# Fused two-layer token-mixer kernel: 104 units of modulation weights taken from rounded matmuls on TensorE to multiply-and-sum instructions on VectorE

## The edit

Three groups of four units per layer stay on TensorE, all in the gaps at the layer norms. The other 104 units are stored transposed: the partition is the output column and the 1024 free elements are the inputs. They leave the ring and are neither rounded nor split. Each is loaded into one of four new buffers (`mrow`) by the same queue, placed between the loads of the ordinary units. ScalarE and VectorE make SiLU of the two conditioning rows, copied to all partitions, in PSUM banks 4 to 7, once for layer 0's first feed-forward, once for its second and once for layer 1's first. VectorE then takes two instructions per unit, one for each row, that multiply 1024 elements with the PSUM row and sum them into a column of `modr`.

VectorE does 20 of these units in each layer's first gate-and-up stage, 20 (layer 0) and 24 (layer 1) in the down projection after it, and 20 in layer 0's second gate-and-up stage. The layer norm's running sums move from banks 6 and 7 to 2 and 3.

```diff
@@ -57,7 +57,7 @@
 U_FFN = U_GU + U_DOWN
-U_F1 = U_FFN + U_MOD1
+U_F1 = U_FFN + 4
 
@@ -72,49 +72,69 @@
 
-def weave(firsts, mods):
-
-    seq, firsts = [], list(firsts)
-    for n, b in enumerate(mods):
-        k = len(firsts) // (len(mods) - n)
-        mine, firsts = firsts[:k], firsts[k:]
-        lead, last = mine[:-1], mine[-1:]
-        for m in range(4):
-            seq += lead[(m * len(lead) + 3) // 4:((m + 1) * len(lead) + 3) // 4]
-            seq.append(("mod", b, m))
-        seq += last + [("turn", b, 0)]
-    return seq + firsts
-
-
 ITEMS = (U_MOD // 4, (U_MOD - U_MOD0) // 4)
+PE_ITEMS = [(0, 6, n - 1) for n in ITEMS]
+ROW_BLOCKS = [[4 * b + m for b in range(ITEMS[l]) if b not in PE_ITEMS[l] for m in range(4)] for l in range(L)]
+NM = 4
+N_F1 = (20, 20)
+N_DOWN = (20, 24)
+N_F2 = (20, 0)
+
+
+def row_units():
+
+    made, n = [], 0
+    for l in range(L):
+        gu = {f: 1 + (f in (8, 14)) for f in range(4, NF)}
+        down = [(N_DOWN[l] - 1 - b) // 7 + 1 for b in range(7)]
+        plan = []
+        for f, k in gu.items():
+            plan += [("f1", f, 2 * f + 1)] * k
+        for b, k in enumerate(down):
+            plan += [("down", b, U_GU + 3 * b + 2)] * k
+        assert len(plan) == N_F1[l] + N_DOWN[l]
+        if N_F2[l]:
+            for f, k in gu.items():
+                plan += [("f2", f, 2 * f + 1)] * k
+        assert len(plan) == len(ROW_BLOCKS[l])
+        for (phase, at_, unit), u in zip(plan, ROW_BLOCKS[l]):
+            made.append((n, l, phase, at_, unit, u))
+            n += 1
+    return made
+
+
+ROW_UNITS = row_units()
+
+
+def rows_until(l, phase):
+
+    order = ("f1", "down", "f2")
+    return sum(1 for r in ROW_UNITS if (r[1], order.index(r[2])) <= (l, order.index(phase)))
 
     first = parts_of("gu", 0, 4)
-    gap, rest = mods(0), weave(parts_of("gu", 4, U_GU), range(1, 6))
-    hg, n0, nm, si, sp, n2 = (((7,), (8, 9)), (10,), (11,), (12,), (13, 14, 15), (16,)) if l < L - 1 else (
-        ((7,), ()), (8,), (9,), (10,), (11, 12), ())
+    gap, rest = mods(0), parts_of("gu", 4, U_GU)
     return {
         "f1": (first + gap if l == 0 else gap[:3] + first + gap[3:]) + rest[:1] + [("turn", 0, 0)] + rest[1:],
-        "hd": mods(6)[:3] + parts_of("gr", 0, 2) + parts_of("hf", 0, 2) + mods(6)[3:]
-        + parts_of("hf", 2, 3) + [("turn", 6, 0)] + parts_of("hf", 3, 8) + parts_of("hq", 0, 4)
+        "hd": mods(1)[:3] + parts_of("gr", 0, 2) + parts_of("hf", 0, 2) + mods(1)[3:]
+        + parts_of("hf", 2, 3) + [("turn", 1, 0)] + parts_of("hf", 3, 8) + parts_of("hq", 0, 4)
         + parts_of("hi", 0, 1) + parts_of("hg", 0, 1),
-        "hg": weave(parts_of("mv", 0, 1) + parts_of("mo", 0, 1), hg[0]) + weave(
-            parts_of("mq", 0, 4) + parts_of("mk", 0, 1), hg[1]) + parts_of("mk", 1, 4),
-        "n0": parts_of("bg", 0, 1) + weave(parts_of("bg", 1, 2), n0),
+        "hg": parts_of("mv", 0, 1) + parts_of("mo", 0, 1) + parts_of("mq", 0, 4) + parts_of("mk", 0, 4),
+        "n0": parts_of("bg", 0, 2),
         "ml": [(n, b, 0) for n, b in (("xbc", 0), ("bg", 2), ("xbc", 1), ("bg", 3), ("xbc", 2), ("bg", 4),
                                       ("xbc", 3), ("bg", 5), ("xbc", 4), ("xbc", 5))],
-        "nm": weave(parts_of("mz", 0, 1), nm),
-        "si": weave(parts_of("bg", 6, 12), si),
-        "sp": weave(parts_of("bg", 12, 21), sp),
-        "n2": weave(parts_of("bg", 21, 24), n2),
-        "f2": mods(ITEMS[l] - 1) + [("turn", ITEMS[l] - 1, 0)],
+        "nm": parts_of("mz", 0, 1),
+        "si": parts_of("bg", 6, 12),
+        "sp": parts_of("bg", 12, 21),
+        "n2": parts_of("bg", 21, 24),
+        "f2": mods(2) + [("turn", 2, 0)],
     }
 SEQ = [sequence(l) for l in range(L)]
-SLOTS = {"hg": (10,) * 15 + (8,) * 3, "n0": (40, 72, 10, 6), "ml": (1,) * 8, "nm": (4, 1, 1), "si": (1,) * 6,
+SLOTS = {"hg": (10,) * 15 + (8,) * 3, "n0": (40, 40, 10, 6), "ml": (1,) * 8, "nm": (4, 1, 1), "si": (1,) * 6,
          "sp": (1,) * 16, "n2": (6, 1, 1)}
@@ -223,6 +243,9 @@
         modrows = (modrow, at("modrow_b", [P, MIX], e0 - 2 * 1536 - 2 * 1536 - 2 * 1536)[0])
+        made, e9 = region(e0, *[(f"mrow{i}", [P, D]) for i in range(NM)], ("cnd", [P, 2, D]), ("mprod", [P, D]))
+        mrow, cnd, mprod = made[:NM], made[NM], made[NM + 1]
+        assert e9 <= 229376
         (pos, hmask_in), _ = region(arena, ("pos", [P, KC, NL_TOK]), ("hmask_in", [P, 2, len(LEVELS), P // 2]))
@@ -419,10 +446,8 @@
                 return WIDE[name]
-            if name in ("mod", "turn") and (phase == "hd" or phase == "f1" and b == 0):
+            if name in ("mod", "turn"):
                 return (6,)
-            if name in ("mod", "turn"):
-                return (2 if phase == "hg" and b in (8, 9) else MOD_BANK[phase],)
             two = GATE_BANKS[phase] if name == "bg" else BANKS[name]
@@ -577,12 +602,42 @@
 
-                stream(UF1, U_GU + U_MOD1, lambda k: ins["w_f1"][l, k])
-                stream(UD1, U_DOWN, lambda k: ins["w_down"][l, 0, k])
+                def unit_of(k, src):
+                    w = width(l, k)
+                    sp.wait_ge(w_used, glob(l, k + 1))
+                    sp.dma_start(raw[in_set(k)][:, 0:w], src[:, 0:w]).then_inc(raw_loaded[in_set(k)], 16)
+
+                def row_block(n):
+                    if n >= NM:
+                        sp.wait_ge(row_used, n - NM + 1)
+                    sp.dma_start(mrow[n % NM][:, :], ins["w_row"][n]).then_inc(row_loaded[n % NM], 16)
+
+                def beside(phases, last):
+                    for k in range(last + 1):
+                        yield k, [n for n, l_, phase, _, unit, _ in ROW_UNITS
+                                  if l_ == l and phase in phases and min(unit + 3, last) == k]
+
+                for k, rows_ in beside(("f1", "down"), U_FFN - 1):
+                    if k < U_GU:
+                        for u in range(5) if k == 0 else (k + 4,):
+                            unit_of(UF1 + u, ins["w_f1"][l, u])
+                    else:
+                        unit_of(UD1 + k - U_GU, ins["w_down"][l, 0, k - U_GU])
+                    for n in rows_:
+                        row_block(n)
                 stream(UM, my().U_IN, lambda k: ins["w_in"][sum(U_IN[:l]) + k])
                 stream(UM + my().U_IN + U_BR, U_OUT, lambda k: ins["w_out"][l, k])
-                stream(my().UF2, U_GU + 4, lambda k: ins["w_f2"][l, k])
+                if N_F2[l]:
+                    for k, rows_ in beside(("f2",), U_GU - 1):
+                        for u in range(5) if k == 0 else (k + 4,):
+                            unit_of(my().UF2 + u, ins["w_f2"][l, u])
+                        if k == 6:
+                            sp.dma_start(cnd[:, :, :], ins["cond_rows"]).then_inc(cnd_loaded, 16)
+                        for n in rows_:
+                            row_block(n)
+                else:
+                    stream(my().UF2, U_GU + 4, lambda k: ins["w_f2"][l, k])
                 stream(my().UD2, U_DOWN, lambda k: ins["w_down"][l, 1, k])
@@ -693,6 +748,8 @@
 
+                if j == 0 or j == 2 and N_F2[l]:
+                    pe.wait_ge(row_used, rows_until(l, "down" if j == 0 else "f2"))
                 gap(0)
@@ -1153,6 +1209,7 @@
 
+            act.dma_start(cnd[:, :, :], ins["cond_rows"]).then_inc(cnd_loaded, 16)
             act.wait_ge(cond_loaded, 16 * 4)
@@ -1220,6 +1277,15 @@
 
+            def conditioned(n, first, turn_):
+
+                act.wait_ge(evac, my().first_evac["turn", turn_] + 1 + passed(evac))
+                if first:
+                    act.wait_ge(cnd_loaded, 16 * first)
+                for i in range(2):
+                    af(banks8[:, 4 + 2 * i:6 + 2 * i, :].rearrange("p a b -> p (a b)"), cnd[:, i, :], ACT.Tanh,
+                       scale=0.5).then_inc(cnd_t, 1)
+
             def ffn(l, j, u0):
@@ -1240,6 +1306,8 @@
                         if ends:
                             gate_out(l, item)
+                        if what == "turn":
+                            conditioned(2 * l, 1 if l == 0 else 0, 0)
                 else:
                     (gap, part, _), (gap_turn, _, _) = my().parts["f2"][3:]
@@ -1250,6 +1318,8 @@
                     gate_out(l, gap_turn)
+                    if N_F2[l]:
+                        conditioned(1, 2, 2)
                     each_unit(act, u0 + 9, U_GU - 12, at_gate)
@@ -1363,8 +1433,9 @@
                 elif what == "turn":
+                    at_ = 4 * PE_ITEMS[now["l"]][b]
                     body = lambda n, bank: act.copy(
-                        modr[:, 4 * b:4 * b + 4, :].rearrange("p a b -> p (a b)"), bank[:, 0:8])
+                        modr[:, at_:at_ + 4, :].rearrange("p a b -> p (a b)"), bank[:, 0:8])
                 elif what == "mq":
@@ -1679,6 +1750,33 @@
 
+            def conditioned(n):
+
+                for i in range(2):
+                    dve.wait_ge(cnd_t, 2 * n + i + 1)
+                    bank = banks8[:, 4 + 2 * i:6 + 2 * i, :].rearrange("p a b -> p (a b)")
```

(97 more changed lines are left out.)

## The computation

```python
mod_ctx = jnp.einsum('d,lde->le', jax.nn.silu(c_ctx), w_mod) + b_mod          # w_mod: (2, 1024, 9 * 1024)
mod_lat = jnp.einsum('bd,lde->lbe', jax.nn.silu(c), w_mod) + b_mod[:, None]

def _layer(x, mod, p, states):
    sh1, sc1, g1, sh2, sc2, g2, sh3, sc3, g3 = jnp.split(mod, N_MOD, axis=-1)
    x = _layernorm(ALPHA * x + 0.5 * g1 * _swiglu(_modulate(x, sh1, sc1), ...), ...)
    y, new_states = _token_mixer(_modulate(x, sh2, sc2), p, states)
    x = _layernorm(ALPHA * x + g2 * y, ...)
    x = _layernorm(ALPHA * x + 0.5 * g3 * _swiglu(_modulate(x, sh3, sc3), ...), ...)
    return x, new_states
```

## The kernel as it stood

| | |
|---|---|
| median of 3 runs | 2514.19 us (2502.11 to 2517.63) |
| the profiled execution, span | 2502.2 us |
| PE (TensorE matmul) busy | 2350.6 us, 94% |
| PEld (weight load) busy | 2177.1 us, 87% |
| DVE (VectorE) busy | 1170.4 us, 47% |
| ACT (ScalarE) busy | 998.8 us, 40% |
| POOL (GpSimd) busy | 1432.5 us, 57% |
| matmuls of modulation units (line 639) | 576, in 144 units |
| moved by DMA | 322.88 MB, 129 GB/s |
| granted TensorE clock, mean | 0.975 |

### One profiled run, no edit

How to read it: one execution, slowest core, us unless ns; L and a number is a source line. 1 busy time by engine, 2 the same in 40 slices (tenths; PEclk the granted TensorE clock), 3 DMA queues, 4 the chain that set the end, 5 groups by cost and what they waited for, 6 DMA issues and landing times.

```text
span 2502.2 us, 35186 instructions
## 1 busy us (share of the span) xinstructions
PE 2350.6 (94%) x13306; PEld 2177.1 (87%) x13306; DVE 1170.4 (47%) x1730; ACT 998.8 (40%) x1512; POOL 1432.5 (57%) x604
## 2 busy tenths in 40 slices
PE   5999998999989998999999999999998998999997
PEld 2899998889877888999989999887988778989997
DVE  4343317475563366544234342383647436654422
ACT  5434336322544543532254333543243444352322
POOL 4777655545455665655548775464443656555552
PEclk8999999999999999999999999999999999999998
DMA  6444433333334333333335443342232433333332
GB/s 245 160 160 160 146 124 135 113 104 123 114 123 133 127 129 123 121 126 124 123 123 171 162 169 125 116 142 99 86 117 85 151 113 103 113 133 127 125 116 72
DMA packets 95590, 322.88 MB, mean 129 GB/s; under 512 B 11104, under 2 KB 17504, under 8 KB 95200
## 3 DMA queue, kind: packets, MB, share of 16 engines
q1 hardware_dynamic: 88128, 312.02, 36.4%
q10 hardware_dynamic: 7328, 8.97, 1.1%
HBM read 316.75 MB, written 4.20 MB: 128 GB/s over the span
## 4 chain that ended last, share of the span: by engine, by line
PE 46%; issue 23%; POOL 22%; DVE 5%; ACT 2%; DMA 1%; POOLq 0%; SPq 0%; ACTq 0%; DVEq 0%
POOL wlo L597 22%; PE ps L630 11%; PE ps L632 10%; PE ps L631 10%; PE ps L639 2%; PE ps L831 1%; PE ps L779 1%; PE ps L780 1%; PE ps L781 1%; PE ps L1065 1%; PE ps L1066 1%; PE ps L1067 1%; PE ps L646 1%; ACT whi L1141 1%; PE ps L915 1%
## 5 line engine op out<-in xcount | busy, mean ns | idle before, releaser
L597 POOL TENSOR_TENSOR wlo<-raw,whi 128x1024 fp32r<-128x1024 f32 (+2 forms) x600 | 1432.3, 2400 | 1032.2 <-ACT whi L1141 1007.5
L1141 ACT CAST whi<-raw 128x1024 fp32r<-128x1024 f32 (+1 forms) x600 | 617.7, 1038 | 890.8 <-DMA raw<-in_w_f 422.7
L630 PE MATMUL ps<-h_hi,whi 128*128 128x384 f32 x2176 | 746.4, 343 | 13.6 <-POOL wlo L597 6.8
L632 PE MATMUL ps<-h_hi,wlo 128*128 128x384 f32 x2176 | 734.3, 337 | 0.0
L631 PE MATMUL ps<-h_lo,whi 128*128 128x384 f32 x2176 | 734.1, 337 | 0.0
L630 PEld LDWEIGHTS ps<-h_hi,whi 128*128 128x128 f32 x2176 | 413.9, 190 | 31.5 <-issue 9.6
L631 PEld LDWEIGHTS ps<-h_lo,whi 128*128 128x128 f32 x2176 | 414.0, 190 | 5.4 <-issue 0.8
L632 PEld LDWEIGHTS ps<-h_hi,wlo 128*128 128x128 f32 x2176 | 413.4, 190 | 0.0
L630 PE MATMUL ps<-act_hi,whi 128*128 128x384 f32 x704 | 238.4, 339 | 3.0 <-DVE vb L1691 2.5
L632 PE MATMUL ps<-act_hi,wlo 128*128 128x384 f32 x704 | 237.9, 338 | 0.0
L631 PE MATMUL ps<-act_lo,whi 128*128 128x384 f32 x704 | 237.8, 338 | 0.0
(11 more groups left out here) (291 smaller groups left out, 2875.2 us busy)
## 6 DMA issues: line engine op xcount, KB each, us to landing
raw<-in_w_f SPq DMA_DIRECT2D x232, 512.0 KB, 3.2
raw<-in_w_in SPq DMA_DIRECT2D x216, 512.0 KB, 3.2
raw<-in_w_down SPq DMA_DIRECT2D x64, 512.0 KB, 3.2
raw<-in_w_down SPq DMA_DIRECT2D x32, 384.0 KB, 2.9
raw<-in_w_branch SPq DMA_DIRECT2D x24, 512.0 KB, 3.2
raw<-in_w_mod SPq DMA_DIRECT2D x16, 512.0 KB, 5.2
raw<-in_w_out SPq DMA_DIRECT2D x16, 512.0 KB, 3.2
x<-in_x ACTq DMA_DIRECT2D x1, 1536.0 KB, 6.5
```

The lines of the kernel that those rows point to most:

```text
L597: nc.gpsimd.tensor_tensor(wlo[s][:, 0:w], raw[s][:, 0:w], whi[s][:, 0:w].bitcast(F32), ALU.subtract).then_inc(w_split, 1)
L630: mm(out, hi_, xh[:, xc, :], start=start and n == 0, stop=False)
L632: last = mm(out, lo_, xh[:, xc, :], start=False, stop=stop and n == len(chunks) - 1)
L1141: act.copy(whi[s][:, 0:w], raw[s][:, 0:w]).then_inc(w_hi, 1)
```

## Expected

The prediction took TensorE to bound the kernel nearly everywhere. From 2514 us it took 48 (gate-and-up) and 44 (mixer) and added 10 (down projection, conditioning rows): 2432 us, between 2395 and 2478.

## On the chip

Change in run time: -4.7%.

The changed kernel takes 2389.38 us (median of 4 runs, 2383.11 to 2403.39), against 2511.16 us for the kernel before in the same comparison: a ratio of 0.9531, with a 95% interval of 0.9495 to 0.9566. The two profiled executions span 2502.2 and 2381.3 us, 120.9 us apart.

The account below looks back on a forecast made before the run.

Parts of the forecast that it names:

- The gate-and-up stages: In the two first feed-forwards, nothing but TensorE is waited for, so 40 units and 10 turns return in full: 48 us.
- a product of 1024 elements: VectorE's added work: 1.25 us for each product with a PSUM operand, 2.6 us a unit, 270 us in all.
- the prediction's 3.8 and 2.6: First gate-and-up: VectorE's 3.8 us a pair plus 2.6 us for a unit, 6.5 us, stays below TensorE's 8.3 us.
- The mixer: 64 units leave the mixer's slots; 55 to 60% of 76 us comes back, about 44 us.
- The wait that was feared: In the mixer, part of TensorE's removed work turns into waits for VectorE's chain, leaving about 44 of 76 us.
- the count of 76 us: TensorE work removed with the mixer's 64 units, at about 1.1 us a unit, turns included.
- Its 0.4 us for a turn: Estimated TensorE time for the turn of each of 26 groups, added to 114 us of matmuls: about 124 us.
- What was added: Late last sums in the down projections, with three or four units a block on VectorE, and conditioning rows: 10 us.
- The rival that would have made it slower: VectorE's new products slowed beside GpSimd to 4.6 us each, ending near 2700 us; chance of slower 0.07.

## Review

### Why the prediction was wrong

**The gate-and-up stages: right.** The prediction gave back the 40 units and 10 turns of these stages in full, 48 us, and 49.0 us came back. TensorE bounded these stages before and after: the 100 us from 100 to 200 us are fully busy in both kernels. VectorE's new work fitted beneath, as reckoned: a product of 1024 elements took 1.22 us where 1.25 were estimated, and VectorE's work came to 77 us in 12 pairs of units, 6.4 us a pair, as the prediction's 3.8 and 2.6 add up to (it wrote 6.5).

**The mixer: this step failed, and it is the main cause of the measured outcome.** The prediction took 76 us of TensorE's work out of the mixer but granted only 44 us of it, because VectorE's chain was said to take up the rest. The mixers became 100.0 us shorter (607.2 to 544.7 and 583.9 to 546.4 us). With 60 of the 64 modulation units simply left out of the mixers of the kernel before, and nothing given to VectorE, the kernel became 90 us faster (2508 to 2418 us), so the units' going alone pays nearly all of it. The wait that was feared, in the loop over the state-space heads, grew from 3.8 to 8.5 us in layer 0 and from 6.2 to 8.5 us in layer 1; TensorE's whole idle time in the mixers fell all the same, from 77 us (39.4 + 37.8) to 68 us (34.7 + 33.5). That VectorE was busy 65 to 71 us of 100 in some stretches said nothing on whether TensorE waited for it: in the stretch of the kernel before in which VectorE was busy 71 us, TensorE was busy 98.

**What the 100 us are made of.** The table is counted from the traces, one execution of each kernel, both mixers together. At any time TensorE runs at least one ordinary matmul, or runs modulation matmuls and turns alone, or is idle, so the three middle columns add up to the length. The ordinary matmuls are the same 5915 or 5916 in every row. The last column is the time for which the granted clock was 1.2 in place of 2.4 GHz. The last four rows are runs that leave modulation values out.

| both mixers, us | length | ordinary matmuls | modulation alone | idle | at half clock |
|---|---|---|---|---|---|
| kernel before | 1191.1 | 1039.2 | 74.7 | 77.2 | 68 |
| changed kernel | 1091.1 | 1017.4 | 5.5 | 68.2 | 34 |
| before, 60 units out | 1099.7 | 1022.1 | 9.8 | 67.7 | 44 |
| before, 60 units out of the ring, their matmuls and turns kept | 1170.2 | 1031.4 | 74.4 | 64.5 | 51 |
| before, matmuls of 64 units cut short, ring kept | 1182.1 | 1063.9 | 23.2 | 95.0 | 130 |
| before, the same and the turns out | 1157.3 | 1050.8 | 7.0 | 99.6 | 102 |

From the first row to the second, 69 us are modulation work that is gone, so the count of 76 us was near. Another 9 us are idle time, which was forecast to grow by 32. The last 22 us are ordinary matmuls that became no fewer: half the drop in the time at half clock, 17 us, covers most of it. The prediction had no term for the clock. Its 0.4 us for a turn came from no row, and it was too small: where 16 turns were taken out beside the cut matmuls, modulation work alone fell from 23.2 to 7.0 us, 1.0 us a turn.

**Why taking only part would not have done it.** Four runs of the kernel before, changed in the mixer alone, show that a unit had two prices: its matmuls and turns on TensorE, and its passage through the ring of weight buffers (load, ScalarE's rounding, GpSimd's split). With the matmuls cut to one of 32 columns, but loading, rounding and splitting kept, 2508 us became 2502 us. With the turns and their copies gone too, 2505 us became 2481 us. With the ring's part gone and the matmuls and turns kept, 2505 us became 2492 us. With 60 of 64 units gone altogether, 2508 us became 2418 us. TensorE needs 1.1 us for such a unit and GpSimd 2.4 us, side by side. Where only TensorE's part went, it waited for GpSimd's split (13.9 and 14.4 us in layer 0's mixer where it had been 4.7), its idle time grew by 18 and 22 us in both mixers, and the time at half clock rose from 68 us to 130 and 102. So the modulation matmuls had filled time that the ring would have left idle or slow. The change moved the units out of both, and that is why it got it all. The prediction priced TensorE alone and did not see that the ring's relief had to come with it. Which of the ring's three steps binds is read from the wait for GpSimd alone; no run takes them apart.

The Trainium skill, "TensorE: Matmul & The Clock Gate", section "What's actually happening" in Part 1, says that the clock gate passes pulses according to how busy the engine has been. The runs agree in part: the two with the most idle time (95 and 100 us) had the most time at half clock (130 and 102 us). Idle time alone does not order them: with 64 us idle the clock was at half for 51 us, in the changed kernel with 68 us idle for 34. What set the clock in each place stays open.

**What was added: under-priced.** The prediction set 10 us aside for late sums in the down projection and for the conditioning rows. The down projections took 28.1 us more (97.2 to 104.3 and 95.5 to 116.5 us). This second miss ran against the first: the mixers gave 56 us more than forecast and the down projections took 18 us more, so the total is 40 us off and by luck not 56. The step that was missed is a loop between queues. The row loads stand in the weights' own queue, in order, and a row load waits until VectorE has freed one of four buffers; the weights behind it wait too. The waits of that queue in layer 1's down projection, changed kernel:

```profile
SPq L613 <- DVE mprod L1768: 68.4, 21, 10.4
...
SPq L608 <- PE ps L687: 5.6, 3, 2.8
```

Before, that queue waited in this stage for TensorE alone:

```profile
SPq L575 <- PE ps L632: 81.7, 24, 5.4
```

Late weights hold up ScalarE, which rounds them in order and makes the squares for the layer norm behind them. Its order of time (start, length, and in brackets the idle time before and what ended it):

```profile
1459.04 1.05 ACT L1197 CAST whi<-raw 128x1024 fp32r<-128x1024 f32 x1 [13.38 <-DMA raw<-in_w_down]
1459.99 0.52 ACT L1251 ACTIVATE sq<-x 128x384 f32<-128x384 f32 x1
```

VectorE, which has the running sums behind its products, then waits for that square, and its next products, and so the next free buffer, come later still:

```profile
1456.58 0.56 DVE L1859 TENSOR_TENSOR ps<-ps,x 128x384 f32<-128x384 f32 x1
1460.54 0.57 DVE L1862 TENSOR_TENSOR ps<-ps,sq 128x384 f32<-128x384 f32 x1 [3.40 <-ACT sq L1251]
```

At the end TensorE waits for the last sums, and the granted clock of that stretch is 0.91 where it had been 1.00:

```profile
PE ps L723 <- DVE tb L1862: 13.6, 1, 13.6
```

Two runs of the changed kernel break the loop at one place each. Without these row loads, VectorE's products as long as ever, the time fell from 2389 to 2367 us; with the loads kept and the products cut to 32 columns, to 2365 us. From the first to the last matmul of both down projections it was 190.8 us before, 219.0 in the changed kernel, 194.8 without the loads and 189.8 with the short products. So VectorE's long products alone cost some 4 us and the traffic alone nothing; the other 24 us need both. The prediction had counted only VectorE's, at three or four units a block.

**The rival that would have made it slower did not occur.** The new products were feared to be held up beside GpSimd as the cast is. All 208 took 1206 to 1223 ns, while the cast beside them took 1722 ns for 384 elements. The 2700 us named for this rival were also too low by its own terms: at 4.6 us a product, the 44 units of the two down projections alone would have taken VectorE 405 us in stages of 193 us. The Trainium skill, "SBUF — State Buffer", section "SBUF: two separate sides", says that VectorE and GpSimd exclude each other on a shared pair of ports only if VectorE runs in a fast mode that uses it or has two inputs in SBUF while GpSimd reads SBUF. The trace agrees for the new products, which take one input from PSUM and never took longer than 1223 ns.

### What to carry to other kernels

Price a unit of work on every engine that it passes, and ask what the bounding engine would wait for if only its own part went: here TensorE's part alone was worth 6 to 25 us, the ring's alone 14 us, and both 90 us. A busy share of 65 to 71% on another engine is no ground for a discount; the waits by name are, and they were a few us. When a new load joins a queue that issues in order, look for a buffer in it that is freed by the engine which in the end waits for that queue.

### What the runs showed of the hardware

Cutting matmuls can leave the time where it was: with the matmuls of 40 modulation units in layer 0's mixer cut to one short one each (46.07 us busy before, 10.06 after), the stretch became 7 us shorter (607.2 to 600.2 us), its idle time 14 us longer, and the granted clock fell from 0.97 to 0.94. A product with its sum over 1024 elements, one operand in PSUM, took 1.22 us and 0.08 us more to read the sum out.
